# MLP up products as seven block products, with the squared rows kept in HBM between the two halves of the MLP

### Which function is being tuned?

```python
def sq_relu_mlp(h, w_up, w_down):          # h: 1056 x 1024, w_up: 1024 x 4096, w_down: 4096 x 1024
    return jnp.square(jax.nn.relu(h @ w_up)) @ w_down

# in each layer, after the mixer:
h = modulate(rmsnorm(x, norm_ffn_g[i]), sh2, sc2)
x = x + g2[:, None, :] * sq_relu_mlp(h, w_up[i], w_down[i])
```

### Which lines change?

The up product of an MLP is computed for two blocks of 128 hidden channels at a time. Its weights are taken as a 2x2 arrangement of blocks (512 channels in by 128 out) and its rows likewise (512 channels by 528 rows), and the four blocks of the result come from seven products of sums of blocks instead of eight. A product is 24 matmuls: four channel blocks outside, two chunks of 264 columns inside, three float32r parts. The sums of rows are made once for each MLP by VectorE, the sums of weights once for each of the 16 pairs of blocks. The sums of results are formed in PSUM or by VectorE, which also takes the square; the squared rows are stored to a buffer in HBM. Only when all of the up product is done does the down product begin, which loads the squared rows back, 512 channels at a time, and splits them into upper and lower parts. The loops over the eight steps are written out, and the SBUF layout is changed to make room.

The core of the diff (the down product's loops, the layout and the renamed semaphores are left out; `residual` and the down product's matmuls are as before):

```diff
+HALF = ROWS // 2
+QR = HALF // 2
+UNITS = 16
+PRODUCTS = (1, 6, 2, 7, 5, 4, 3)
+A_SEQ = ([(0, 1), (1, 1), (0, 2), (1, 2)] + [(j, p) for j in range(2) for p in (6, 7, 5, 4, 3)]
+         + [(j, p) for j in range(2, UNITS) for p in PRODUCTS])
...
+        hid = nc.dram_tensor("hid_rows", (4 * D, ROWS), F32, kind="Internal").ap()
...
+        def rows_scaled(dve, n, layer, i):
+            k = i % KT8
+            lo, hi = (0, HALF) if i < KT8 else (HALF, SEQ)
+            dve.scalar_tensor_tensor(out=row_home(i), in0=x[:, k, lo:hi], scalar=mod[:, layer, F_SHIFT + 8 + k, 0:1],
+                                     in1=roots(dve, n, lo, hi), op0=ALU.mult, op1=ALU.mult).then_inc(b_scaled, 1)
+        def rows_shifted(act, layer, i):
+            act.wait_ge(b_scaled, 16 * layer + i + 1)
+            act.activation(row_home(i), row_home(i), ACT.Identity,
+                           bias=mod[:, layer, F_SHIFT + i % KT8, 0:1]).then_inc(b_rows, 1)
+        def front_upper(act, layer, i):
+            act.wait_ge(b_rows, 16 * layer + i + 1)
+            act.activation(bh[1 + i // 4][:, i % 4, :], row_home(i), ACT.Copy).then_inc(bh_ready, 1)
+        def front_lower(dve, layer, i):
+            p = 1 + i // 4
+            dve.wait_ge(bh_ready, bl_count(layer, p, i % 4))
+            dve.tensor_tensor(bl[p][:, i % 4, :], row_home(i), bh[p][:, i % 4, :], ALU.subtract).then_inc(bl_ready, 1)
...
+        def back_lower(dve, layer, p):
+            for a in range(2):
+                r = slice(2 * a, 2 * a + 2)
+                dve.wait_ge(bh_ready, bl_count(layer, p, 2 * a))
+                dve.tensor_tensor(bl[p][:, r, :], br[p][:, r, :], bh[p][:, r, :], ALU.subtract).then_inc(bl_ready, 1)
+        def row_sum(dve, out, a_, b_):
+            for a in range(2):
+                r = slice(2 * a, 2 * a + 2)
+                dve.tensor_tensor(br[out][:, r, :], br[a_][:, r, :], br[b_][:, r, :], ALU.subtract).then_inc(b_sum, 1)
...
+        def a_upper(act, layer, q, free=None):
+            j, p = A_SEQ[q]
+            if free is not None:
+                act.wait_ge(*free)
+            if p in (1, 2, 4):
+                a_landed(act, layer, j)
+            else:
+                act.wait_ge(as_ready, 4 * (UNITS * layer + j) + (5, 6, 7, 3).index(p) + 1)
+            act.activation(awh[a_slot(q)][:, :, :], a_block(q), ACT.Copy).then_inc(ah_ready, 1)
+        def a_lower(pool, layer, q):
+            pool.wait_ge(ah_ready, A_N * layer + q + 1)
+            pool.tensor_tensor(awl[a_slot(q)][:, :, :], a_block(q), awh[a_slot(q)][:, :, :],
+                               ALU.subtract).then_inc(al_ready, 1)
+        def psum_of(j, p):
+            if p in (1, 2):
+                return pair[1 if j == 1 else 0]
+            if p == 6:
+                return pair[0 if j < 2 else 1]
+            return pair[2] if p in (7, 4) else pair[3]
+        def a_product(pe, layer, q, free=()):
+            j, p = A_SEQ[q]
+            J = UNITS * layer + j
+            o = psum_of(j, p)
+            for f in free:
+                pe.wait_ge(*f)
+            if p == 1 and j >= 2:
+                pe.wait_ge(c11_read, J)
+                pe.wait_ge(u2_done, J)
+            elif p == 2:
+                pe.wait_ge(p1_copied, J + 1)
+            elif p == 6:
+                pe.wait_ge(c11_read, J + 1 if j < 2 else J)
+                if j:
+                    pe.wait_ge(u2_done, J)
+            elif p == 7:
+                if j:
+                    pe.wait_ge(c_read, 3 * J - 1)
+                else:
+                    pe.wait_ge(bs_scaled, layer + 1)
+            elif p == 5:
+                if j:
+                    pe.wait_ge(c_read, 3 * J)
+                else:
+                    pe.wait_ge(b_scaled, 16 * layer + 16)
+            elif p == 4:
+                pe.wait_ge(u3_done, J + 1)
+            elif p == 3:
+                pe.wait_ge(c_read, 3 * J + 1)
+            pe.wait_ge(al_ready, A_N * layer + q + 1)
+            more = p in (2, 3)
+            for k in range(4):
+                for c in range(2):
+                    r = slice(c * QR, (c + 1) * QR)
+                    if j == 0 and c == 0 and (p < 3 or k % 2 == 0):
+                        pe.wait_ge(bl_ready, bl_count(layer, p, k))
+                    wh, wl = awh[a_slot(q)][:, k, :], awl[a_slot(q)][:, k, :]
+                    pe.matmul(o[:, c, 0:QR], wh, bh[p][:, k, r], start=(k == 0 and not more), stop=False,
+                              skip_group_check=True)
+                    pe.matmul(o[:, c, 0:QR], wh, bl[p][:, k, r], start=False, stop=False, skip_group_check=True)
+                    last = pe.matmul(o[:, c, 0:QR], wl, bh[p][:, k, r], start=False, stop=(k == 3),
+                                     skip_group_check=True)
...
+                a_product(pe, 0, 0, ((down_empty, G_O + 21),))
+                a_product(pe, 0, 1, ((down_empty, G_O + 23),))
...
+                    def tile_out(j, p):
+                        J = J0 + j
+                        half, f, src, stored = {2: (0, 0, c11b, c11_st), 5: (1, 1, c22b, c22_st),
+                                                4: (0, 1, u3b, c21_st), 3: (1, 0, u2b, c12_st)}[p]
+                        if p == 2:
+                            sp.wait_ge(c11_ready, J + 1)
+                        else:
+                            sp.wait_ge(c_ready, 3 * J + (5, 4, 3).index(p) + 1)
+                        row = 256 * j + P * f
+                        sp.dma_start(hid[row:row + P, half * HALF:(half + 1) * HALF],
+                                     src[:, :, :].rearrange("p a b -> p (a b)")).then_inc(stored, 16)
+                    def weights_in(j):
+                        sp.wait_ge(al_ready, a_count(j - 2, 4))
+                        sp.wait_ge(as_ready, 4 * (J0 + j - 1))
+                        load_araw(sp, layer, j)
+                    def hidden_in(g):
+                        for stored in (c11_st, c22_st, c21_st, c12_st):
+                            sp.wait_ge(stored, 16 * (J0 + 2 * g + 2))
+                        if g < 2:
+                            sp.wait_ge(a_done, a_count(UNITS - 1, (1, 7)[g]))
+                        else:
+                            sp.wait_ge(hidl_ready, 32 * layer + 4 * (g - 1))
+                        sp.dma_start(hidr[g % 2][:, :, :], hid[512 * g:512 * (g + 1), :].rearrange(
+                            "(k p) c -> p k c", p=P)).then_inc(hidr_in[g % 2], 16)
...
+                    def weight_sums(j):
+                        a_landed(dve, layer, j)
+                        if j:
+                            dve.wait_ge(al_ready, a_count(j - 1, 3))
+                        w, n = araw[j % 2], 4 * (J0 + j)
+                        w11, w12, w21, w22 = w[:, 0:4, 0:P], w[:, 4:8, 0:P], w[:, 0:4, P:2 * P], w[:, 4:8, P:2 * P]
+                        dve.tensor_tensor(sab[:, 0], w21, w22, ALU.add).then_inc(as_ready, 1)
+                        dve.wait_ge(as_ready, n + 1)
+                        dve.tensor_tensor(sab[:, 1], sab[:, 0], w11, ALU.subtract).then_inc(as_ready, 1)
+                        dve.tensor_tensor(w21, w11, w21, ALU.subtract).then_inc(as_ready, 1)
+                        dve.wait_ge(as_ready, n + 3)
+                        dve.tensor_tensor(sab[:, 2], w12, sab[:, 1], ALU.subtract).then_inc(as_ready, 1)
+                    def squared(t):
+                        dve.scalar_tensor_tensor(out=t[:, :, :], in0=t[:, :, :], scalar=0.0, in1=t[:, :, :], op0=ALU.max,
+                                                 op1=ALU.mult).then_inc(c_ready, 1)
+                    def results(q):
+                        j, p = A_SEQ[q]
+                        J = J0 + j
+                        if p in (1, 2):
+                            return
+                        dve.wait_ge(a_done, Q0 + q + 1)
+                        ps = psum_of(j, p)[:, :, 0:QR]
+                        if p == 6:
+                            dve.wait_ge(p1_copied, J + 1)
+                            if J:
+                                dve.wait_ge(c12_st, 16 * J)
+                            dve.tensor_tensor(u2b[:, :, :], ps, p1b[:, j % 2], ALU.add).then_inc(u2_done, 1)
+                        elif p == 7:
+                            dve.wait_ge(u2_done, J + 1)
+                            if J:
+                                dve.wait_ge(c21_st, 16 * J)
+                            dve.tensor_tensor(u3b[:, :, :], ps, u2b[:, :, :], ALU.add).then_inc(u3_done, 1)
+                            if j + 1 < UNITS:
+                                weight_sums(j + 1)
+                        elif p == 5:
+                            dve.wait_ge(u3_done, J + 1)
+                            if J:
+                                dve.wait_ge(c22_st, 16 * J)
+                            dve.tensor_tensor(c22b[:, :, :], ps, u3b[:, :, :], ALU.add).then_inc(c_read, 1)
+                            dve.wait_ge(c_read, 3 * J + 1)
+                            squared(c22b)
```

(164 more changed lines are left out.)

484 lines of the change are left out of this document (209 added, 275 removed).

### What does the profiler show before the change?

One profiled execution on the slowest core, in us unless ns is written; L12 is line 12 of the kernel. 1 busy time (PEld: TensorE's weight loads), 2 busy tenths in 40 slices (PEclk: granted clock), 3 DMA queues, 4 the chain that ended last, 5 costly groups with the idle time before them and its releaser, 6 DMA issues. The chain is left out here.

```text
span 2357.5 us, 37207 instructions
## 1 busy us (share of the span) xinstructions
PE 2232.9 (95%) x13836; PEld 2057.1 (87%) x13836; DVE 995.6 (42%) x2431; ACT 786.5 (33%) x1414; POOL 634.6 (27%) x387
## 2 busy tenths in 40 slices
PE   5998899689988999999999999889999999999998
PEld 4886589345588999999999999878999999999998
DVE  1524789777435433233333332456332323323323
ACT  4204578656534312212212212454122122121124
POOL 4110111257646222222222222432222222222224
PEclk8998999889999999999999999899999999999999
DMA  8454473500042111111111112101111111111112
GB/s 292 151 172 125 126 239 117 179 18 1 1 135 82 51 49 45 45 44 44 44 53 45 44 44 65 31 15 45 45 45 45 47 51 44 44 44 44 44 46 81
DMA packets 208668, 170.29 MB, mean 72 GB/s; under 512 B 14477, under 2 KB 202109, under 8 KB 208565
## 3 DMA queue, kind: packets, MB, share of 16 engines
q1 hardware_dynamic: 201917, 154.64, 21.1%
q10 hardware_dynamic: 4160, 8.65, 1.0%
q0 software_dynamic: 2496, 5.77, 0.9%
HBM read 155.85 MB, written 11.64 MB: 71 GB/s over the span
## 5 line engine op out<-in xcount | busy, mean ns | idle before, releaser
L525 PE MATMUL pair<-hhi,whi 128*128 128x352 f32 x2184 | 715.5, 328 | 31.2 <-DVE hlo L726 9.8
L526 PE MATMUL pair<-hlo,whi 128*128 128x352 f32 x2184 | 704.4, 323 | 0.0
L527 PE MATMUL pair<-hhi,wlo 128*128 128x352 f32 x2184 | 703.9, 322 | 0.0
L2187 POOL TENSOR_TENSOR wlo<-wraw,whi 128x1024 fp32r<-128x1024 f32 x127 | 304.8, 2400 | 1145.6 <-ACT whi L2132 1144.4
L525 PE MATMUL pair<-hidh,whi 128*128 128x352 f32 x1536 | 495.4, 323 | 0.0
L526 PE MATMUL pair<-hidl,whi 128*128 128x352 f32 x1536 | 492.7, 321 | 0.0
L527 PE MATMUL pair<-hidh,wlo 128*128 128x352 f32 x1536 | 492.2, 320 | 0.0
L537 DVE SCALAR_TENSOR_TENSOR x<-pair,mod,x 128x352 f32<-128x352 f32 (+1 forms) x432 | 247.3, 573 | 514.7 <-PE pair L527 513.7
L525 PEld LDWEIGHTS pair<-hhi,whi 128*128 128x128 f32 x2184 | 411.8, 189 | 42.7 <-issue 21.0
L526 PEld LDWEIGHTS pair<-hlo,whi 128*128 128x128 f32 x2184 | 412.9, 189 | 0.4
L527 PEld LDWEIGHTS pair<-hhi,wlo 128*128 128x128 f32 x2184 | 411.8, 189 | 0.5
(11 more groups left out here) (283 smaller groups left out, 1962.0 us busy)
## 6 DMA issues: line engine op xcount, KB each, us to landing
wraw<-in_w_up_dram SPq DMA_DIRECT2D x64, 512.0 KB, 3.9
wraw<-in_w_down_dram SPq DMA_DIRECT2D x64, 512.0 KB, 3.4
mraw_i<-in_w_mod_dram SPq DMA_DIRECT2D x20, 1024.0 KB, 5.8
mraw_q<-in_w_mod_dram SPq DMA_DIRECT2D x12, 1024.0 KB, 5.2
mraw<-in_w_mod_dram SPq DMA_DIRECT2D x8, 1024.0 KB, 10.0
wraw<-in_dsa_w_in_dram SPq DMA_DIRECT2D x16, 512.0 KB, 6.0
mraw_w<-in_w_mod_dram SPq DMA_DIRECT2D x8, 1024.0 KB, 5.1
wraw<-in_dsa_w_o_dram SPq DMA_DIRECT2D x16, 512.0 KB, 4.0
```

What stands on the lines that cost most here:

```text
L525: pe.matmul(out, a, hi[:, kr, r], start=(n == 0), stop=False)
L526: pe.matmul(out, a, lo[:, kr, r], start=False, stop=False)
L527: last = pe.matmul(out, b, hi[:, kr, r], start=False, stop=(n == len(ks) - 1))
L2187: pool.tensor_tensor(wlo[:, slot(k), :], wraw[:, slot(k), :], whi[:, slot(k), :], ALU.subtract).then_inc(lo_ready, 1)
```

### What were the times without the change?

| what | value |
|---|---|
| time, median of 3 runs | 2360.91 us (2360.14 to 2364.72) |
| span of the profiled execution | 2357.5 us (no time of its own is recorded for it beside the span) |
| mean granted TensorE clock | 0.972 of full speed |
| busy share: TensorE matmul, weight load | 95%, 87% |
| busy share: VectorE, ScalarE, GpSimd | 42%, 33%, 27% |
| matmuls with 352 columns in the MLPs and projections | 2184 and 1536, each in three parts |
| HBM read, written | 155.85 MB, 11.64 MB |

### Did it help?

Run time stayed within half a per cent, up by 0.26%.

The kernel after took 2366.9 us (median of 13 runs, 2361.6 to 2368.5) against 2360.9 us before (13 runs); the ratio is 1.0026, 95% interval 1.0017 to 1.0035. The change saves matmul time and loses a little more than it saves elsewhere.

The account below looks back on a forecast made before the run. The prediction took TensorE to bound the MLPs: 82 us of matmul gain less 40 us of stalls at starts and turns left 42 us, giving 2319 us, range 2292 to 2352.

Parts of the forecast that it names:

- 40 us were forecast: MLP starts and turns to the down product: stalls of 16 us more and about 4 us for each layer.
- The matmuls' gain: Up products: 5376 matmuls of 264 columns at 121 ns take 650 us, against 732 us before; 82 us gained.
- The step that failed first: Down product: stores, squares and weight sums within a 20 us unit have slack; row splitting priced only at the turn.
- the 8 forecast: Turn from up to down product: splitting reloaded rows on ScalarE and VectorE costs about 4 us per layer.
- The other candidate: Experiments' rival for the lost gain: squared rows' HBM traffic, 34.6 MB more written and read; no chance given.
- The second term that was mis-sized: Start of each MLP: 22 us of stall, partly replacing existing gaps, so 16 us more for each layer.
- The prediction's strongest way to a loss: Up matmuls: dense weight loads make each 130 ns; 33 us gain against 40 us stalls, 2368 us; slower 0.10.

### Why was the prediction wrong?

- **The main cause of the outcome: the new work on the rows, most of it VectorE's, puts back 87 us where 40 us were forecast.** Without the second half's rows, sums and splits at the two starts the kernel took 2315.0 us, without the division of the reloaded rows into upper and lower parts (their split) 2329.9 us, without both 2280.7 us, against 2366.9 us with everything in: 51.9, 37.0 and 86.2 us. Of the 87 us, 52 lie at the starts of the MLPs, 14 at the turn from the up to the down product and 22 in the down products.
- **The matmuls' gain was forecast right.** The prediction took 121 ns for a matmul of 264 columns and a gain of 82 us for the 5376 that replace 4608 of 352. Measured: 120.7 ns (1657 in 200 us) and 83.3 us. The run without both parts of the new work was 81 us faster than the kernel before, so the gain is real.
- **The step that failed first: the down product got no term.** The prediction priced the splitting of the reloaded rows only at the turn (4 us a layer) and went on to stores, squares and weight sums, which it found to have slack. But two subtractions stand ahead of the additions to x in VectorE's order and hold them up for 4.6 us, until the PSUM banks are full and TensorE waits. The down products took 754.2 us instead of 732.2 us (+22): some 15 us in and right behind these waits, and some 5 us because the first matmuls behind the turn's wait ran at half clock. Moving the subtractions of the later blocks to GpSimd gave 2347.7 us, with 14.5 us less in the down products. The turns took 13.6 us instead of the 8 forecast: the four splits there took 6.9 us and not 5.0, because one of them met a weight split of GpSimd. The other candidate, the squared rows' way through HBM, falls: loading 12 of 16 blocks less changed nothing (2366.0 us), and the 2280.7 us were reached with all loads and stores in place.
- **The second term that was mis-sized: the starts, 52 us more instead of 32.** The chain itself was sized well: VectorE delivers the first summed block 21 us after the norm (about 20 forecast), and TensorE waits 14.1 + 5.7 us in layer 0 and 17.3 + 5.7 us in layer 1 (22 forecast). What failed was to let the idle time that stood at the starts before replace a part of it, 6 us a layer: with the rows' chain left out, 9 and 20 us still stood at the two starts beyond the matmuls, about what stood there before the change (8 and 22 us by the same measure; the prediction had read 12.5 and 13.5 us from two stretches). The new waits came on top. Also, the matmuls right behind the waits ran at half clock. By the trace some 15 us went to slow matmuls at the two starts, but most of them in time in which VectorE was the limit: when TensorE was given other matmuls to do while it waited, the products behind the last wait took 304.4 us instead of 307 us, about 2.6 us a layer.
- **The single durations were read from operations that ran undisturbed.** The prediction took 1.3 us for 1056 columns, from operations with one input in PSUM. Alone a subtraction with both inputs in SBUF took 1.25 us, so the size was right; but at the start six beside GpSimd's weight splits took 10.05 us, 1.7 us each, and in the down product a pair took 4.63 us. The trace of before showed this already, in a row that the prediction didn't use: the split of 704 columns took 0.94 us alone and 1.6 to 2.1 us while GpSimd worked. The Trainium skill, "SBUF — State Buffer", section "Who interferes with whom", says that a VectorE instruction with two SBUF inputs contends with a GpSimd instruction that reads SBUF, and that the port pair which the two share is an exclusive lock. The trace agrees: the second subtraction of the pair ended 1.1 us after GpSimd's 3.12 us split, and the additions to x, with one input in PSUM, keep their 0.58 us. Undisturbed, a pair would have ended 2.1 us sooner, and the waits of 0.45 us would not have arisen: an estimate from the trace, which no run tried.
- **The prediction's strongest way to a loss was the wrong one.** It had a matmul at 130 ns because of dense weight loads, ending at 2368 us. The time came out near that by chance: matmuls took 120.7 ns, and the loss came from the waits.

### What carries over to other kernels?

In this kernel a cut of an eighth in the columns of a product was worth its matmuls only where the sums that it needs lay on engines that were ahead of TensorE; at a start, where everything waits for one norm, they weren't, and there the sums' engine set the time. Price added work by the order of its engine's queue: what stands behind it, how long PSUM banks can wait, and which neighbour it collides with. Where VectorE and GpSimd both subtract from SBUF, try the subtractions on one of them: with GpSimd doing both in the down product, this kernel became 0.7% faster than before the change. And don't count idle time that is there already against a new wait without asking whether the two can overlap: here they added up.

### What did the runs show of the hardware?

- Float32r matmuls with new weights each time cost almost by columns: 158.9 ns for 352 and 120.7 ns for 264 at full granted clock (2.4 GHz), so 38.2 ns for 88 columns, 0.434 ns each, and by the same line some 6 ns fixed. The loads of 128x128 weights, one for each matmul, showed no cost of their own at 264 columns.
- After waits of 14 and 17 us the granted clock was half (1.2 GHz) for the next matmuls: 0.63 and 0.77 on average in the two stretches from 780 to 820 us. With extra matmuls from 791.9 us on, in the wait, it was 1.00 from 800 to 820 us. Behind the 7 us waits at the turn it was half as well: 0.74 on average from 1120 to 1140 us.
- One GpSimd subtraction of 1056 columns took 2.47 us (median of 56) and VectorE's 1.25 us, but a VectorE subtraction that met one of GpSimd's took up to 3.47 us. In the down product the slower engine was the better place (2347.7 us against 2366.9 us). GpSimd loses too: its weight split took 2.42 us, and 3.12 us where VectorE's subtraction had begun 0.4 us before it.
